# Masked scores in the bank of the small transposes, in a two-layer retention and gMLP step on eight cores

### What is the reference?

```python
def _retention_block(q, k, v, s0, lg):
    ...
    scores = jnp.einsum('bihd,bjhd->bhij', q, k) * decay[None]
    o = jnp.einsum('bhij,bjhe->bihe', scores, v)
    cross = jnp.exp((idx[:, None] + 1.0) * lg[None, :])
    o = o + jnp.einsum('bihd,bhde->bihe', q, s0) * cross[None, :, :, None]
    k_dec = k * jnp.exp((L - 1.0 - idx)[:, None] * lg[None, :])[None, :, :, None]
    s1 = jnp.exp(L * lg)[None, :, None, None] * s0 + jnp.einsum('bjhd,bjhe->bhde', k_dec, v)
    return o, s1
```

### What was edited?

The scores of all chunks but those of the last unit (the last four of 64) are written to bank Z, and the multiply with the mask reads the bank they were written to. The last unit keeps X. The waits follow from the bank: the score matmuls wait for Z's last reader, and the second update matmul, which writes X, for X's last reader other than the masked scores. Z's other users in these chunks are `sample_T`, seven times, and `flush`, from the last unit on.

```diff
             def scores(g):
                 m, c = divmod(g, 4)
                 par, cs = m % 2, slice(c * 128, (c + 1) * 128)
-                pt, free = take(('sc', g), X)
+                pt, free = take(('sc', g), X if g >= NG - NCH else Z)
                 if c == 0:
...
                 if g >= 2:
                     dve.wait_ge(po_full, g - 1)
-                dve.tensor_tensor(scb[g % 2][:], bank[X][:, 0:128], mask[:, g // 16, :], ALU.mult)._wait_ge(sc_full, g + 1).then_inc(sc_dve, 1)
+                dve.tensor_tensor(scb[g % 2][:], bank[home[('sc', g)]][:, 0:128], mask[:, g // 16, :], ALU.mult)._wait_ge(sc_full, g + 1).then_inc(sc_dve, 1)
```

### What did one profiled run look like?

The page is one execution under the profiler, slowest core; times in us unless marked ns, Lnnn a source line. Parts: engine busy times, 40 slices in busy tenths (PEclk is TensorE's granted clock), DMA queues, the critical chain, the costliest instruction groups (busy, mean ns, idle before and its releaser), DMA issues.

```text
span 1209.8 us, 16616 instructions; the slowest of 8 cores (1200.4 to 1209.8 us)
## 1 busy us (share of the span) xinstructions
PE 1119.5 (93%) x5610; PEld 504.4 (42%) x5610; DVE 753.2 (62%) x1146; ACT 446.9 (37%) x651; POOL 529.0 (44%) x707
## 2 busy tenths in 40 slices
PE   4699998999899999968869989999999999999997
PEld 1244443444344434423324444444444444444443
DVE  1166656666666656748657856655567668555676
ACT  0256555655566555534212243333300333433200
POOL 4066656665666566634322211433332126333322
PEclk9899999999999999998989999999999999999998
DMA  9979877567755875798875769443353862532232
GB/s 158 196 207 240 216 217 207 176 187 209 209 183 185 220 188 188 184 238 186 171 207 146 203 135 183 100 70 70 70 127 134 151 114 40 109 59 50 67 109 103
DMA packets 103061, 187.97 MB, mean 155 GB/s; under 512 B 40112, under 2 KB 48592, under 8 KB 96560
## 3 DMA queue, kind: packets, MB, share of 16 engines
q1 hardware_dynamic: 77072, 98.69, 27.9%
q0 software_dynamic: 8496, 54.66, 27.5%
q10 hardware_dynamic: 17408, 33.56, 7.6%
HBM read 172.14 MB, written 61.01 MB: 193 GB/s over the span
## 4 chain that ended last, share of the span: by engine, by line
PE 76%; DMA 8%; DVE 8%; issue 3%; POOL 2%; SPq 1%; ACT 1%; DVEq 0%; ACTq 0%; POOLq 0%
PE ps L673 17%; PE ps L549 15%; PE ps L432 8%; PE ps L430 7%; PE ps L639 7%; PE ps L443 6%; DMA sb_stu<-st 3%; DVE sb_ropet L903 2%; PE ps L482 2%; DMA sb_slab<-w 2%; DMA sb_R<-x 2%; PE ps L490 2%; PE ps L471 1%; PE ps L513 1%; PE ps L563 1%
## 5 line engine op out<-in xcount | busy, mean ns | idle before, releaser
L673 PE MATMUL ps<-sb_XT,sb_slab 128*128 128x512 bf16 x1024 | 232.3, 381 | 3.0 <-ACT sb_gelu L851 2.8
L1314 POOL TENSOR_TENSOR sb_YT<-sb_gelu,sb_mixt 128x512 bf16<-128x512 f32 x64 | 81.3, 1270 | 147.8 <-DVE sb_mixt L1120 140.3
L673 PEld LDWEIGHTS ps<-sb_XT,sb_slab 128*128 128x128 bf16 x1024 | 97.9, 98 | 112.1 <-ACT sb_gelu L851 2.9
L430 PE MATMUL ps<-sb_XT,sb_slab 128*128 128x512 bf16 x512 | 123.3, 385 | 14.3 <-DMA sb_slab<-w 12.0
L432 PE MATMUL ps<-sb_slab,sb_XT 128*128 128x512 bf16 x512 | 125.5, 391 | 3.3 <-DMA sb_slab<-w 3.3
L443 PE MATMUL ps<-sb_slab,sb_XT 128*128 128x512 bf16 x512 | 123.9, 386 | 0.0
L549 PE MATMUL ps<-sb_slab,sb_gTi 128*128 128x512 bf16 x512 | 117.8, 388 | 4.8 <-DMA sb_gTi<-gscr 3.5
L916 DVE SCALAR_TENSOR_TENSOR sb_stu<-sb_stu,ps 128x1024 f32<-128x1024 f32 x64 | 78.0, 1219 | 69.6 <-PE ps L514 56.3
L732 ACT ACTIVATE sb_s1b<-sb_stu 128x1024 bf16<-128x1024 f32 x64 | 67.6, 1057 | 128.1 <-DVE sb_stu L916 126.7
L639 PE MATMUL ps<-sb_slab,sb_XT 128*128 128x512 bf16 x512 | 113.0, 382 | 1.4 <-ACT sb_gvs L835 1.4
L549 PE MATMUL ps<-sb_slab,sb_YT 128*128 128x512 bf16 x512 | 111.4, 379 | 1.7 <-POOL sb_YT L1314 1.7
(11 more groups left out here) (150 smaller groups left out, 1775.3 us busy)
## 6 DMA issues: line engine op xcount, KB each, us to landing
sb_slab<-w POOLq DMA_DIRECT2D x47, 1024.0 KB, 12.2
sb_stu<-st SPq DMA_DIRECT2D x64, 512.0 KB, 4.6
ss<-sb_stu ACTq DMA_DIRECT2D x64, 512.0 KB, 4.5
gscr<-sb_gt SPq DMA_DIRECT2D x64, 128.0 KB, 4.6
sb_R<-x SPq DMA_DIRECT2D x16, 512.0 KB, 4.6
x1scr<-sb_R SPq DMA_DIRECT2D x16, 512.0 KB, 3.5
sb_R<-x1scr SPq DMA_DIRECT2D x16, 512.0 KB, 4.0
y<-sb_R SPq DMA_DIRECT2D x16, 512.0 KB, 2.6
```

Source lines behind the costliest of these rows:

```text
L430: ins = pe.matmul(pt, col[s % 6][:, i, k, :], XT[:, b, k, :], start=(k == 0), stop=(k == 7))
L673: ins = pe.matmul(pt, col[sl % 6][:, t, k, :], XT[:, 2 * hf + bl, k, :], start=(k == 0), stop=(k == 7))
L1314: pool.tensor_tensor(YT[:, 4 * u[1] + u[2], 512 * u[3]:512 * u[3] + 512], gelu[q % 3][:], mixt[q % 2][:], ALU.mult).then_inc(yt_pool, 1)
```

### How long did it take before?

| | before |
|---|---|
| measured time, median of 3 | 1215.37 us (1215.14 to 1220.62) |
| profiled execution, its own time | 1211.39 us |
| its span, slowest of 8 cores | 1209.8 us (cores 1200.4 to 1209.8) |
| TensorE matmuls busy | 1119.5 us, 93% |
| VectorE busy | 753.2 us, 62% |
| GpSimd busy | 529.0 us, 44% |
| ScalarE busy | 446.9 us, 37% |
| retention chunks, first to last scores | 42.2 to 572.1 us |

### What was predicted before the run?

The prediction took TensorE to set the pace in the retention part. Long waits (4 to 6 us) and small waits (3 us) were summed to 7 us, a little perhaps lost, giving 1209 us, range 1203 to 1215.5.

### What happened to the run time?

The kernel now needs 0.56% less time.

| | before | after |
|---|---|---|
| time, median of 22 runs each | 1215.97 us | 1209.09 us |
| ratio to before, 95% interval | | 0.9944 (0.9921 to 0.9966) |
| scores of chunk 2 to scores of chunk 60, median of the cores | 455.4 us | 442.4 us |
| chunks 17, 33 and 49, each | 10.2 to 13.1 us, mostly 11.8 | 9.35 to 9.42 us |
| chunks 19, 35 and 51, each | 7.83 us | 7.01 us |

The change saves 0.56%, about 7 us. The ratio compares the undisturbed runs alone, and since the profiled execution of the changed kernel had its cores 6 and 7 at a lower clock than the others, cores 0 to 5 of it are read here (spans 1193.8 to 1205.6 us), beside all eight of before. A chunk's length is the distance from its score matmuls (L455) to the next chunk's.

The account below looks back on a forecast made before the run.

Parts of the forecast that it names:

- The cause: Second update matmul, writing bank X, waited for VectorE to read the masked scores: 11.7 us in eight waits; bank Z removes it.
- The long waits: In the worst chunks, most of the update matmul's wait moves to the sample's outer product, giving back about 1.3 us.
- The term of the long waits: Eight long waits of the second update matmul in the retention part, together worth an estimated 4 to 6 us.
- The small waits: Ordinary chunks with a late multiply: two update matmuls 0.36 us apart instead of 0.22; some two dozen, 0.14 each, 3 us.
- The loss at the end: A little of the 7 us may be lost to state loads and to another of eight cores being slowest.
- The way to the other side: Scores in Z queue behind small-transpose copies; TensorE idles elsewhere, falls to the lower clock more often: about 1219 us; slower 0.06.

### Why was the prediction right in its time, and where its steps missed?

The time came out where it was forecast, 1209 us, but that exact hit is luck, as two errors met: the gain in the chunk loop was about twice the forecast (13 us instead of 7), and about half of it didn't reach the end. The terms of the forecast, 4 to 6 and 3 us, also add up to 7 to 9; its 7 took their low end.

**The cause was named rightly.** The kernel is faster because the second update matmul no longer waits for VectorE to read the masked scores out of its bank. With that wait put back alone, and the scores left in the new bank, the kernel took 1220.65 us, as long as the kernel before on the same chip (1220.65 us; ratio 1.0012, 0.9974 to 1.0050), and the chunk loop 455.4 us from chunk 2 to chunk 60, as before the change, against 442.4 with it.

**The long waits do move, partly, as forecast.** The forecast was that VectorE goes straight from the multiply with the mask to the state update, and that TensorE then waits for this at the sample's outer product. So it was in the chunk that was followed (chunk 33 of core 0): the two start at 312.17 and 312.37 us, and the outer product waits 0.62 us. The forecast had missed a second place: the projection in between waits 1.03 us for its PSUM bank, which the rotary multiplies read late. The sum, 1.65 us, is still a microsecond less than the 2.64 us of before.

**The term of the long waits was too small.** Eight waits were counted, and put at about 1.3 us for the worst and 4 to 6 us in all. Measured, of the 64 chunks: the three worst (17, 33, 49) fell by 2.4 us each, 7.2 in all, and chunks 19, 35 and 51 by 0.82 each, 2.5 in all. That is 9.7 us. One of the eight, 1.20 us in chunk 58, went and gave nothing: as the forecast said of all chunks, the key transposes still wait there for VectorE to read the sample's update out of the pair of banks, and chunks 57 to 59 together took 26.3 us before and after. What was underrated is the clock. After the idle time of 2.64 us TensorE ran at the lower of its two levels (1.2 instead of 2.4 GHz; the granted clock was 0.50 over 3 us behind one such wait, and 0.86 over the whole chunk): the eight projection matmuls took 3.33 us instead of 1.89. The forecast had this projection within its 1.3 us; the clock alone cost 1.65 us a chunk. With the old wait kept and only filled with repeated matmuls in those three chunks, they took 10.17 to 10.20 us instead of mostly 11.8, the clock stayed at 1.00, and the kernel took 0.9953 of its time before (0.9924 to 0.9983). So 4.1 (by the whole loop) to 4.8 (by the three chunks) of the 13 us that the loop gained were clock. The Trainium skill, in "TensorE: Matmul & The Clock Gate", section "HAM oscillation — how this bites in real kernels", describes a loop in which matmuls wait for a DMA between bursts, and each burst after such a wait starts at the low clock. Here the wait was for VectorE, and the trace agrees at 20 of the 24 worst waits; at the other four the clock held.

**The small waits were sized rightly.** Two dozen of 0.14 us, 3 us, were forecast; 21 chunks became 0.07 to 0.23 us shorter, and all the chunks outside the named ones together 3.5 us.

**The loss at the end was too small.** "A little" was to be lost to state loads. The loop's 13 us are about 5.5 if the medians of the other stretches are added: the interval from chunk 60 to 61, where the output projection sets in, grew from 17.7 to 20.9 us, the rest of layer 0 by about 1.6 us and layer 1 from 500.6 to 502.8 us, and chunk 2 began 0.4 us later; over 22 runs the kernel gained 7. For the first of these the traces show the wait: VectorE waited for the first residual tile 11.5 us in the median of the cores, where it had waited 8.3, which is as much more as the interval grew. On the core with the longest wait (14.88 us, before 7.57) the tile's load was issued 12 us earlier than before (518.8 instead of 530.6 us), but the tile was used only 2.7 us earlier (534.0 instead of 536.7). Between issue and use the DMA engines were full, as they had been before (a share of 0.96 from 530 to 537 us). The stretch on this core after the change; the last three values are the granted clock, the share of the DMA engines and GB/s:

```profile
518.00:534.00 16.00, 5.99 (x29) 2.38 (x29) 1.14 (x3) 0.17 (x1) 0.07 (x1) 0.86 0.98 252
```

With this load moved ahead of a state load in its queue, the wait fell from 11.5 to 9.2 us and the interval from 20.9 to 18.5 only, so queue order was a part of it; that the transfers themselves are the rest is likely but not shown. The Trainium skill, in "DMA: Bandwidth & Descriptors", section "Issuing engines are not separate DMA queues", says that transfers run on the same 16 DMA engines, whichever engine issued them. The trace fits in that the share of these 16 stood at 0.98; no run here sets one issuing engine against another. The clock fell there as well: over the interval from chunk 60 to 61 it was 0.85 to 0.92 after and 0.88 to 1.00 before, so part of the loss may be slow matmuls behind the longer wait. What the 1.6 us in layer 0 and the 2.2 us in layer 1 are stays open; they are differences between medians of single executions.

**The way to the other side didn't come.** It was that scores in the new bank wait for the copies that empty the small transposes, and that TensorE falls to the lower clock more often. Scores waited for such a copy once for long, 11.4 us ahead of chunk 1 on one core, but the wait for the sample state at the same place had been 10.2 us there. In the loop TensorE fell to the lower clock less often, not more: its granted clock from chunk 2 to chunk 60 was 0.99 before and 1.00 after.

### What carries over to other kernels?

When two results share a PSUM bank, look for the second writer that waits for the first one's reader, and ask what else that reader's engine has in its queue: here a matmul waited for rotary multiplies that it has nothing to do with. Price a wait of TensorE by the whole stretch behind it, from the same work at both clocks in the trace, not by the idle time alone: 2.64 us of idling cost 1.65 more in slow matmuls, and splitting the idle time in two cost none of that. When a chunk's length is read from a marker, ask whether the marker itself waits: three chunks changed by up to 1.9 us here, and together by nothing. Before a gain inside a loop is carried to the end, look at what the DMA engines do at the hand-over: here a load that was issued 12 us earlier, into engines at a share of 0.98, was used 2.7 us earlier.

### What did the runs show of the hardware that was not expected?

- The clock fell after the same 2.64 us of idling in 20 of 24 chunks and held in 4, with the same instructions in all of them: 11.83 and 11.86 us at 0.86 against 10.17 at 1.00 on one core.
- Two idle times of 1.03 and 0.62 us within one chunk left the clock at 1.00, and the chunks at 9.35 to 9.42 us on every core.
- The issue of three DMA transposes held the queue of SyncE for 10.07 to 13.25 us on the eight cores before, and for 10.70 to 14.92 us on six cores after; the load issued right behind them took 0.47 us to issue on core 4:

```profile
483.42 14.92 SPq L1357 DMA_TRANSPOSE sb_gTi<-gscr  x3
498.49 0.47 SPq L1344 DMA_DIRECT2D sb_stu<-st  x1
```
